# Attention loop regrouped: forget sums as row products, value pages of four samples at a time, scores one pair ahead, eight convolution rounds behind the loop

### Which function is being tuned?

```python
def forgetting_attention_prompt(q, k, v, logf):
    c = jnp.cumsum(logf, axis=1)
    ...
        s = jnp.einsum('bqhd,bkhd->bhqk', q_blk, k).astype(jnp.float32) * scale
        bias = jnp.transpose(c_blk, (0, 2, 1))[..., None] - c_keys[:, :, None, :]
        mask = k_pos[None, :] <= q_pos[:, None]
        p = jax.nn.softmax(jnp.where(mask, s + bias, -jnp.inf), axis=-1).astype(v.dtype)
        return jnp.einsum('bhqk,bkhd->bqhd', p, v)

def forgetting_attention_sample(q, k_new, v_new, logf_new, cache_k, cache_v, cache_logf, page_table):
    k_past = cache_k[page_table].reshape(DB, past, N_HEADS, HEAD_DIM)
    v_past = cache_v[page_table].reshape(DB, past, N_HEADS, HEAD_DIM)
    ...
    after = lax.cumsum(lf_all, axis=1, reverse=True) - lf_all
    s = jnp.einsum('bqhd,bkhd->bhqk', q, k_all).astype(jnp.float32) * scale + bias
    ...
    return jnp.einsum('bhqk,bkhd->bqhd', p, v_all)

def conv_branch(u, prev, conv_w, conv_b, conv_norm_g, conv_norm_b):
    y, new_prev = causal_depthwise_conv(u, prev, conv_w, conv_b)
    y = layer_norm(y, conv_norm_g, conv_norm_b)
    return jax.nn.silu(y), new_prev

def merge_branches(att, conv, g_attn, g_conv, w_attn_proj, w_conv_proj, w_out):
    a = att.reshape(N, L, ATTN_WIDTH) @ w_attn_proj
    c = conv @ w_conv_proj
    return (jax.nn.sigmoid(g_attn) * a + jax.nn.sigmoid(g_conv) * c) @ w_out

def trunk_layer(...):
    ...
    h = layer_norm(res, ln1_g, ln1_b)
    h = layer_norm(DEEPNORM_ALPHA * h + routed_experts(h, w_router, b_router, w_gate_up,
                                                        b_gate_up, w_down, b_down), ln2_g, ln2_b)
```

### What was edited?

The forget sums are made once, ahead of the last section, as rows (two copies of 16 rows of 384 sums), and enter each head's scores as one product of a selecting column with that row, so three score products stand where five stood and ScalarE scales no columns. A step of the loop now takes two value pages of four samples in place of eight pages of one; the four samples stand in the four quarters of the result's rows, and the masking and turning of the own heads run twice and not eight times. The scores of pair i+1 are made ahead of step i's values, and the probabilities have two buffers. Three convolution rounds run in a step; the last eight run behind the loop, between the products with the attention gate, and the attention projection is split 5, 2, 1 tiles around the layer norm's sums where it was split 2, 6. The load of the new forget row is issued by ScalarE, earlier. Some semaphores are merged.

```diff
-            sp.wait_ge(sem["logf_stored"], 32)
-            sp.dma_start(logf_row[:, :], lfs_rows.rearrange("s (o h) -> o s h", o=1))\
-                .then_inc(sem["logf_new_loaded"], 16)
...
-            for r in range(4):
-                load_pages(vpages, 0, r, 4 + r, K_USES)
+            def load_values(i):
+
+                for a in range(4):
+                    load_pages(vpages, 2 * a + i // 4, i % 4, 4 + 4 * (i % 2) + a, i // 2 + (0 if i % 2 else K_USES))
+
+            load_values(0)
             sp.wait_ge(sem["scores_done"], NS)
             sp.wait_ge(sem["self_done"], 1)
             sp.wait_ge(sem["kv_stored"], 16 * 2 * NT)
-            for r in range(4):
-                load_pages(vpages, 1, r, 8 + r, 0)
-            for s in range(2, NS):
-                for r in range(4):
-                    load_pages(vpages, s, r, 4 + 4 * (s % 2) + r, s // 2 + (0 if s % 2 else K_USES))
-                if s < 6:
-                    load_w(proj_w[0][:, :, 256 * (s - 2):256 * (s - 1)], SEC, s - 2)
+            load_values(1)
+            for i in range(2, NS):
+                load_values(i)
+                if i < 6:
+                    load_w(proj_w[0][:, :, 256 * (i - 2):256 * (i - 1)], SEC, i - 2)
...
+            pe.wait_ge(sem["logf_done"], 1)
+            for base in (0, 64):
+                out = pb[6][base:base + H, 0:2 * P]
+                mm(out[:, 0:P], logf[:, 0, :], tri[:, :], start=True, stop=False)
+                mm(out[:, P:2 * P], logf[:, 0, :], onesm, start=False, stop=False)
+                last = mm(out[:, P:2 * P], logf[:, 1, :], tri[:, :], start=False, stop=True)
+            last.then_inc(sem["forget_sums"], 1)
...
-            def values(s, rounds):
-
-                out, window = pb[5 + s % 2], slice(s // 2 * 2 * H, (s // 2 + 1) * 2 * H)
-                for r in rounds:
-                    if r == 0 and s >= 2:
-                        pe.wait_ge(sem["own_masked"], s - 1)
-                    if r < 4:
-                        buf = 4 + 4 * (s % 2) + r
-                        pe.wait_ge(full[buf], 32 * (s // 2 + 1) + (0 if s % 2 else 32 * K_USES))
-                    for g in (2 * r, 2 * r + 1):
-                        for half in range(2):
-                            cols = slice(half * 512, (half + 1) * 512)
-                            q = 2 * (g % 2) + half
-                            if g <= NPG:
-                                v = v_nat[:, 2, cols] if g == NPG else \
-                                    ring[:, buf, (g % 2) * D + half * 512:(g % 2) * D + (half + 1) * 512]
-                                last = mm(out[32 * q:32 * q + 32, :], S_smp[:, g, window], v,
-                                          start=r == 0, stop=g >= NPG - 1)
-                    last.then_inc(free[buf] if r < 4 else sem["v_mm"], 1)
-
-            def turn_own_heads(s):
-
-                pe.wait_ge(sem["own_masked"], s + 1)
-                if s:
-                    pe.wait_ge(sem["smp_out"], s)
-                for j in range(4):
-                    last = mm(pb[7][:, 2 * j:2 * j + 2], own_heads[:, j * P:(j + 1) * P], half_rows[:, :],
+            def values(i, odd):
+
+                group, slots = i // 4, 4 + 4 * (i % 2)
+                if i % 4 == 0 and not odd and group:
+                    pe.wait_ge(sem["own_masked"], group)
+                if not odd:
+                    for a in range(4):
+                        pe.wait_ge(full[slots + a], 32 * (i // 2 + 1) + (0 if i % 2 else 32 * K_USES))
+                g = 2 * (i % 4) + odd
+                for half in range(2):
+                    for a in range(4):
+                        v = ring[:, slots + a, odd * D + half * 512:odd * D + (half + 1) * 512]
+                        last = mm(pb[5 + half][32 * a:32 * a + 32, :], S_smp[:, g, 32 * a:32 * a + 32], v,
+                                  start=g == 0, stop=False)
+                        if odd and half:
+                            last.then_inc(free[slots + a], 1)
+                if g == NPG - 1:
+                    for half in range(2):
+                        for a in range(4):
+                            last = mm(pb[5 + half][32 * a:32 * a + 32, :], S_smp[:, NPG, 32 * a:32 * a + 32],
+                                      v_nat[:, 2, half * 512:(half + 1) * 512], start=False, stop=True)
+                    last.then_inc(sem["v_mm"], 1)
+
+            def turn_own_heads(group):
+
+                pe.wait_ge(sem["own_masked"], group + 1)
+                if group:
+                    pe.wait_ge(sem["smp_out"], group)
+                for k in range(KT):
+                    last = mm(pb[7][:, 4 * k:4 * k + 4], own_heads[:, k * P:(k + 1) * P], quarter_rows[:, :],
                               start=True, stop=True)
                 last.then_inc(sem["own_turned"], 1)
 
-            def head_pair(i):
-
-                par = i % 2
-                pe.wait_ge(sem["pair_staged"], i + 1)
+            def scores(i):
+
                 for hh in range(2):
                     if i:
-                        pe.wait_ge(sem["probs_done"], i * 2 + (hh - 1))
-                    r = slice(64 * hh, 64 * hh + 64)
-                    s0, s1 = pb[hh][:, 0:P], pb[hh][:, P:3 * P]
-                    mm(s0, qT[r, i, 0:P], kT[r, i, 0:P], start=True, stop=False)
-                    mm(s0, decay[par][:, hh, 0, :], after, start=False, stop=True)
-                    mm(s1, qT[r, i, P:2 * P], kT[r, i, 0:SEQ], start=True, stop=False)
-                    mm(s1[:, 0:P], decay[par][:, hh, 1, :], after, start=False, stop=False)
-                    mm(s1, decay[par][:, hh, 2, :], ones_after[:, :], start=False, stop=True)\
+                        pe.wait_ge(sem["scores_read"], i * 2 + (hh - 1))
+                    r, c = slice(64 * hh, 64 * hh + 64), slice(64 * hh, 64 * hh + H)
+                    column = 64 * hh + 2 * i + hh
+                    mm(pb[hh][:, 0:3 * P], ident[c, column:column + 1].to_broadcast([H, P]), c_rows[c, :],
+                       start=True, stop=False)
+                    mm(pb[hh][:, 0:P], qT[r, i, 0:P], kT[r, i, 0:P], start=False, stop=False)
+                    mm(pb[hh][:, P:3 * P], qT[r, i, P:2 * P], kT[r, i, 0:SEQ], start=False, stop=True)\
                         .then_inc(sem["scores_mm"], 1)
-                values(i, range(0, 2))
-                if i:
-                    turn_own_heads(i - 1)
-                values(i, range(2, 3))
+
+            def turn_probs(i):
+
                 for hh in range(2):
                     pe.wait_ge(sem["probs_done"], i * 2 + (hh + 1))
                     for c in range(3):
-                        last = tr(bank(2 + hh, 4)[:, c, :], probs[:, hh, c * P:(c + 1) * P], ident[:, :])
+                        last = tr(bank(2 + hh, 4)[:, c, :], probs[i % 2][:, hh, c * P:(c + 1) * P], ident[:, :])
                     last.then_inc(sem["turned_mm"], 1)
-                values(i, range(3, 5))
+
+            def prompt_values(i):
+
                 if i:
                     pe.wait_ge(sem["oT_copied"], i)
                 for hh in range(2):
...
                 last.then_inc(sem["prompt_read"], 1)
 
             pe.wait_ge(sem["proj_used"], 2 + 8 * SEC)
+            pe.wait_ge(sem["forget_rows"], 1)
+            scores(0)
             pe.wait_ge(sem["sample_exps"], 1)
             for i in range(NS):
-                head_pair(i)
+                if i + 1 < NS:
+                    scores(i + 1)
+                values(i, 0)
+                turn_probs(i)
+                if i == 4:
+                    turn_own_heads(0)
+                values(i, 1)
+                prompt_values(i)
 
             for j, (a, b) in enumerate(((SEQ - (W - 1), SEQ), (SEQ, TOK))):
                 if j == 1:
...
                     last = tr(bank(2 + k // 4, 4)[0:b - a, k % 4, :], u_val[:, k, a:b], ident[:, :])
                 last.then_inc(sem["uout_turned"], 1)
 
-            pe.wait_ge(sem["sum_part"], 1)
-            mm(pb[0][:, 0:SH], onesm, part, start=True, stop=True).then_inc(sem["sum_spread"], 1)
-            turn_own_heads(NS - 1)
+            pe.wait_ge(sem["peak_steps"], 4)
+            mm(pb[0][:, 0:SH], onesm, part, start=True, stop=True).then_inc(sem["peak_moved"], 1)
+            turn_own_heads(1)
+
+            pe.wait_ge(sem["att_done"], 1)
+            pe.wait_ge(sem["smp_out"], 3)
+            project(attT, SEC, sem["gated"], 0, range(0, 5))
 
             pe.wait_ge(sem["conv_done"], 3)
             for k in range(KT):
                 last = mm(pb[6][:, 0:TOK], onesm, y_conv[:, k, :], start=(k == 0), stop=(k == KT - 1))
-            last.then_inc(sem["mean_mm"], 1)
-
-            pe.wait_ge(sem["att_done"], 1)
-            pe.wait_ge(sem["smp_out"], NS + 1)
-            project(attT, SEC, sem["gated"], 0, range(0, 2))
-
-            pe.wait_ge(sem["squares"], 1)
+            last.then_inc(sem["moments_mm"], 1)
+            project(attT, SEC, sem["gated"], 0, range(5, 7))
+
```

(215 more changed lines are left out.)

11 lines of the change are left out of this document (6 added, 5 removed).

### What does the profiler show before the change?

One profiled execution on the slowest core, in us unless ns is written; L12 is line 12 of the kernel. 1 busy time (PEld: TensorE's weight loads), 2 busy tenths in 40 slices (PEclk: granted clock), 3 DMA queues, 4 the chain that ended last, 5 costly groups with the idle time before them and its releaser, 6 DMA issues.

```text
span 1512.0 us, 22420 instructions
## 1 busy us (share of the span) xinstructions
PE 1428.7 (94%) x6955; PEld 673.7 (45%) x6956; DVE 623.7 (41%) x1389; ACT 297.5 (20%) x746; POOL 189.2 (13%) x205
## 2 busy tenths in 40 slices
PE   8988899899999999999999999999999999999996
PEld 6766686344774333333333333333333333333333
DVE  0498868998324332232322323233232232323224
ACT  1202012444301312111211211121121121112111
POOL 1345530000000000100100010000010011001000
PEclk9999999999999899999999999999999999999998
DMA  9799986892941899999999999899999999999853
GB/s 273 234 358 373 379 288 268 318 371 96 355 161 49 326 364 418 417 418 417 418 417 417 418 417 418 321 351 418 418 418 418 417 417 417 416 418 417 349 212 140
DMA packets 148146, 526.80 MB, mean 348 GB/s; under 512 B 21317, under 2 KB 62846, under 8 KB 115323
## 3 DMA queue, kind: packets, MB, share of 16 engines
q1 hardware_dynamic: 112302, 389.69, 66.2%
q0 software_dynamic: 34816, 134.23, 22.4%
q10 hardware_dynamic: 989, 2.40, 0.4%
HBM read 522.83 MB, written 4.40 MB: 349 GB/s over the span
## 4 chain that ended last, share of the span: by engine, by line
PE 44%; DMA 40%; DVE 6%; SPq 3%; DVEq 3%; issue 2%; ACT 1%; POOL 0%; POOLq 0%; ACTq 0%
DMA ring<-in_w_down 23%; DMA ring<-in_w_gate_up 15%; PE pb L878 14%; PE pb L541 9%; PE pb L898 8%; PE pb L827 2%; DVEq L1338 2%; PE pb L861 2%; PE pb L634 1%; DVEq L1304 1%; DVE proj L1395 1%; PE pb L733 1%; PE pb L886 1%; DVE proj L1401 1%; SPq L266 1%
## 5 line engine op out<-in xcount | busy, mean ns | idle before, releaser
L878 PE MATMUL pb<-ring,v_nat 128*64 128x512 f32 x2176 | 512.5, 602 | 12.8 <-DMA ring<-in_w_gate_up 11.4
L878 PEld LDWEIGHTS pb<-ring,v_nat 128*64 128x64 f32 x2176 | 144.1, 137 | 279.8 <-issue 257.2
L898 PE MATMUL pb<-ring,proj 128*64 128x512 f32 x1088 | 250.4, 597 | 12.1 <-DMA ring<-in_w_down 11.3
L541 PE MATMUL pb<-xT,ring 128*128 128x264 f32 x1024 | 238.2, 395 | 17.1 <-DMA ring<-in_w_in 16.3
L541 PEld LDWEIGHTS pb<-xT,ring 128*128 128x128 f32 x1024 | 198.0, 194 | 55.9 <-issue 17.0
L494 POOL DMA_DIRECT2D ring<-in_w_down x128 | 91.5, 715 | 1015.6 <-PE pb L898 860.2
L1055 ACT COPY v_nat<-pb 128x512 f32<-128x512 f32 (+1 forms) x108 | 62.9, 585 | 645.2 <-PE pb L827 340.0
L898 PEld LDWEIGHTS pb<-ring,proj 128*64 128x64 f32 x1088 | 73.4, 136 | 158.3 <-issue 129.9
L1690 DVE TENSOR_TENSOR xT<-xT,pb 128x264 f32<-128x264 f32 x256 | 92.5, 423 | 92.8 <-PE pb L861 92.8
L1647 DVE COPY v_nat<-pb 128x512 f32<-128x512 f32 x34 | 23.5, 691 | 194.4 <-PE pb L878 194.4
L457 POOL TENSOR_TENSOR ring<-ring 128x1024 f32<-128x1024 f32 x32 | 87.0, 2725 | 88.6 <-DMA ring<-in_cache_k 41.8
(11 more groups left out here) (304 smaller groups left out, 996.2 us busy)
## 6 DMA issues: line engine op xcount, KB each, us to landing
ring<-in_w_gate_up SPq DMA_DIRECT2D x256, 1024.0 KB, 16.7
ring<-in_w_down POOLq DMA_DIRECT2D x128, 1024.0 KB, 16.3
ring<-in_cache_k SPq DMA_DIRECT2D x64, 512.0 KB, 6.9
ring<-in_cache_v SPq DMA_DIRECT2D x64, 512.0 KB, 6.1
ring<-in_w_in SPq DMA_DIRECT2D x28, 1024.0 KB, 9.7
ring<-q_scratch SPq DMA_DIRECT2D x8, 512.0 KB, 9.3
ring<-in_w_attn_proj SPq DMA_DIRECT2D x4, 1024.0 KB, 9.3
ring<-in_w_out SPq DMA_DIRECT2D x4, 1024.0 KB, 12.2
```

The source lines that it names most:

```text
L541: last = mm(pb[m % 2][:, 0:TOK], w[:, k, (m % 2) * P:(m % 2 + 1) * P], src[:, k, :], start=(k == 0), stop=(k == KT - 1))
L878: last = mm(pb[b][half * CAP:(half + 1) * CAP, :], lhs, ring[:, place, c0:c0 + 512], start=c == 0, stop=c == KT - 1)
L898: last = mm(pb[b][half * CAP:(half + 1) * CAP, :], act_buf[:, 2 * k + t, :], ring[:, place + k, c0:c0 + 512], start=k == 0 and t == 0, sto ...
```

### What were the times without the change?

| | us |
|---|---|
| median of 3 runs | 1507.15 (1506.61 to 1507.64) |
| profiled execution, its time | 1513.61 |
| its span | 1512.0 |
| TensorE busy in the span | 1428.7 (94%) |
| VectorE busy | 623.7 (41%) |
| ScalarE busy | 297.5 (20%) |
| DMA, mean rate over the span | 349 GB/s read from HBM |
| last product of the attention loop ends (timeline) | 372.6 |

### What was expected?

It took the DMA at 395 GB/s to bound the loop, ending near 360 us; gates, rounds, sums, tiles and norm in series then start the convolution projection at about 415, against 415.60, hence 1507 us, range 1500 to 1514.

### Faster or slower?

New time over old: 1.0090, so slower.

The changed kernel takes 1521.16 us, the median of 4 runs (1519.61 to 1523.44), against 1506.88 us for the kernel before on the same chip. The ratio is 1.0090, with a 95% interval of 1.0071 to 1.0109: slower by 14 us.

A forecast was written before the change was run, and what follows sets the result against it.

The forecast's parts named there:

- the balance of the two: Whole kernel: 13 us gained in the attention loop, most of it given back behind the loop, so no change at 1507 us.
- Loop bound by the DMA: Attention loop: VectorE and TensorE drop to about 10 us a pair, while 29.4 MB still takes 74 us at 395 GB/s.
- End of the loop: Attention loop: buffers free near 276 us, last pages land near 350, loop ends near 360 against 372.6 before.
- Rounds, gates, norm: Behind the loop: gates 9.7 us, rounds with sums and gate products about 21, two projection tiles 7.1, variance sums to Silu 13.0.
- Mean sums: Layer norm behind the loop: the mean sums follow VectorE's rounds and gate products, near 391 us, and take 3.7 us.
- its way to slower: Before the mean sums: TensorE idles over 10 us, its clock falls, sums and tiles run long, 1513 us; chance of slower 0.32.
- The start that it was compared with: Convolution projection: starts at about 415 us by the forecast's sum, against 415.60 in the kernel before.
- Everything later in series: Behind the convolution projection's start: all is in series, down to an expert stream at 417 to 418 GB/s, so the whole time moves with that start.

### Why was the prediction wrong?

The forecast was 1507 us and no change, from 1500 to 1514; the measured time is 1521.16. Its mechanism held: the loop gets shorter until it meets the DMA, and the stretch behind it gives time back. The step that failed is the balance of the two. The forecast had 13 us gained in the loop and 12 given back behind it. Measured against a second trace of the kernel before, whose time is near that kernel's median, the loop gained 4.3 us and the stretch behind it grew by 14.7. Four terms were mis-sized: the end of the loop (5.2 us too early), the rounds behind it (1 us too short), the mean sums (2.3 us too short) and the start that the sum was compared with (3.0 us too late).

**What made the kernel slower** is the work moved behind the attention loop. The kernel before with that part alone (three convolution rounds in a step, eight behind the loop, the projection split 5, 2, 1) took 1523.96 us against 1508.38, 15.6 us more. The change with this part put back took 1507.39 us against 1508.40. The part has two halves. With the rounds alone put back into the loop of the changed kernel the time was 1514.71, so the ratio to the kernel before goes from 1.0090 to 1.0039 with the rounds and to 0.9991 with the order, about equal steps. In the traces the start of the convolution projection moves by 8.0 us with the rounds and by 4.0 with the order, so how the loss splits between them is known only roughly. The rounds cost because TensorE waits for them before the mean sums (6.25 us, and then the sums at a low clock). The order costs because six projection tiles, 21.4 us of work for TensorE, used to run between the variance sums and the convolution projection, while VectorE and ScalarE needed 9.3 from the end of those sums to the end of Silu. One tile, 3.6 us, now runs there, and TensorE waits for most of the rest.

**Loop bound by the DMA: right.** The forecast said that the engines' work falls while 29.4 MB of pages and weights still come at 395 GB/s. With half the value bytes the changed loop ended at 350.2 us and not at 365.6; the kernel before with half the bytes ended its loop at 370.4, as ever (369.9). So the limit went from the engines to the DMA, and 15 us of what the lighter loop could have given lie there. The rounds were free in both loops: with four in a step the changed loop ended at 364.9 us (365.6 with three), and with three the loop before ended at 370.8 (369.9 with four). Of the engines' work the forecast had about 10 us a step for VectorE and for TensorE. In a window of 13 us VectorE was busy 9.33, but TensorE 11.49, at a granted clock of 0.87; with half the bytes the same work was done by 350.2 us, so this miss did not set the end of the loop.

**End of the loop, mis-sized.** Forecast 360 us, measured 365.2 for the last product. The first pages were asked for at 278.3 us, not 276, and the last landed at 356.3, so 29.4 MB took 78 us and not 74: a mean of 376 GB/s, where the forecast took the 395 of a full window for the whole stretch. The last product then ended 8.9 us behind that landing, where the forecast had 10.

**Rounds, gates, norm: nearly right.** Gates 9.7 us after the last product of the loop, as forecast, rounds and gate products 22 us (forecast 21), projection tiles 7.1, from the variance sums to the end of Silu 13.0, as forecast.

**Mean sums, mis-sized.** Forecast 3.7 us, measured 6.01. TensorE had waited 6.25 us for VectorE, and in the window from 397 to 403 us its granted clock is 0.63. In the second trace of the kernel before the same sums take 3.81 us at a clock of 1.00, and 3.72 in the changed kernel with the rounds put back, where no such wait stands ahead of them. The forecast named this as its way to slower, with over 10 us of waiting and 1513 us in all; it is 2.3 us of the loss, and not its main cause.

**The start that it was compared with, wrong.** The sum ended at 415 us and was set against 415.60, the start of the convolution projection in the trace of the kernel before that the forecast was read from. That execution took 1513.61 us, 6.5 more than the median of 1507.15 that the forecast started from. A second trace, at 1508.06 us, has the start at 412.64; its loop has one stretch at a low clock of TensorE where the loop of that execution has three. From 415 to 423.00 the sum was 8.0 us short, and another 3.0 us lay in the start that it was set against; less the 0.6 us that the forecast had as a gain, that is the 10.4 us by which the start moved. The rest of the spans differs by 1.1 us. The medians differ by more, 14.3 us, because that second trace is 1.2 us above the median of the runs that the changed kernel was timed beside, and the trace of the changed kernel 1.6 us below its own.

**Everything later in series: right.** From the start of the convolution projection to the end, the spans hold 1093.8 to 1096.4 us in eight traces, of the kernel before, of the changed one and of the kernels in between, whether they start it at 408.5 us or at 428.3.

### What carries over to other kernels?

That an engine is busy all through a loop doesn't show that it is the loop's limit; taking something from it does. VectorE was busy 12.3 us of 13, and a quarter of its rounds taken out didn't bring the loop's end forward (370.8 us against 369.9). The DMA moved 395 GB/s in both loops, and half the bytes shortened only the changed one. Work that fills such a loop can be free there and have a price in a stretch with nothing to hide it, so before it is moved out, read what each engine waits for on the other side. And set a sum against a trace whose own time is the median, or correct the rows by the difference first.

### What was not expected of the hardware?

TensorE's granted clock falls inside the changed loop also where it waits for nothing. In the second step, ahead of any wait for pages, the scores run at a granted clock of 1.00 (2.4 GHz): 0.91 us for a product of 384 columns, 1.64 in the step before. The 16 value products right behind them take 3.41 us at a clock of 0.54, which is 1.2 GHz for most of the time. The same 16 take 1.92 us half a step later and in the kernel before:

```profile
281.66 3.41 PE L636 MATMUL pb<-ring,S_smp 128*32 128x512 f32 x16
...
285.96 1.92 PE L636 MATMUL pb<-ring,S_smp 128*32 128x512 f32 x16
```

Windows of the same stretch (busy time of TensorE, granted clock, DMA share, GB/s):

```profile
278.20:281.60 3.40, 3.40 (x16) 1.00 0.67 182
281.70:285.00 3.30, 3.30 (x17) 0.54 0.97 345
285.90:287.90 2.00, 2.00 (x20) 1.00 1.00 397
```

The mean clock of the window from 300 to 340 us is 0.83 in the changed kernel and 1.00 in the second trace of the one before. What the engine had done before it fell were the six score products of the pair, of 16 and 64 rows, without a wait; the scores of the kernel before also had products of 128 rows, and from the second step on its value products behind them take 1.92 us. Why the clock falls here was not tried and stays open.

In five later steps a wait of 1.3 to 4.2 us for pages stands ahead of such products, and all of these also take 3.1 to 3.6 us. The Trainium skill tells of that pattern in "TensorE: Matmul & The Clock Gate", section "HAM oscillation — how this bites in real kernels": short bursts of products between waits for the DMA start throttled each time. Those five steps look like it, at 3.1 to 3.6 us against 1.92, but these runs don't show the wait to be the cause. With half the value bytes, TensorE waited for nothing from 270 to 340 us, and the products behind the scores still took 3.62, 3.53 and 3.43 us in the second to fourth step; in the last step a wait of 1.65 us stood ahead of them, and they took 1.92. In the middle of the loop the price, 1.5 us a step, seems hidden by the pages, as the DMA is full there at 395 GB/s; no run took the price away to show it.
